# Moving the z projection, the rotary step and the g projection within the first mixer of a decoder step

**Trace summary.** One profiled execution on the slowest core, in us unless ns is written; L12 is line 12 of the kernel. 1 busy time (PEld: TensorE's weight loads), 2 busy tenths in 40 slices (PEclk: granted clock), 3 DMA queues, 4 the chain that ended last, 5 costly groups with the idle time before them and its releaser, 6 DMA issues.

```text
span 1589.3 us, 22288 instructions
## 1 busy us (share of the span) xinstructions
PE 1466.2 (92%) x9382; PEld 1014.0 (64%) x9382; DVE 472.6 (30%) x1304; ACT 201.1 (13%) x419; POOL 125.9 (8%) x155
## 2 busy tenths in 40 slices
PE   7999999999989999999988997859999998998992
PEld 5887677788758888788877874644443443443441
DVE  3345655620532211331188244220000000000003
ACT  2121122101211100000022120020000000000001
POOL 3003414200011100000010001010000000000001
PEclk9998889999999999999999996869999999999997
DMA  9743634745583985334434367537999998999962
GB/s 278 224 135 98 178 97 145 248 143 167 190 306 127 389 314 159 119 126 152 159 125 144 106 219 274 209 117 278 372 409 334 371 410 331 380 398 346 370 231 92
DMA packets 184778, 368.30 MB, mean 232 GB/s; under 512 B 9139, under 2 KB 117963, under 8 KB 184528
## 3 DMA queue, kind: packets, MB, share of 16 engines
q1 hardware_dynamic: 162600, 292.47, 51.7%
q0 software_dynamic: 19264, 71.22, 13.0%
q10 hardware_dynamic: 2816, 3.15, 0.6%
HBM read 339.12 MB, written 28.49 MB: 231 GB/s over the span
## 4 chain that ended last, share of the span: by engine, by line
PE 88%; DVE 5%; DMA 2%; issue 2%; POOL 1%; ACT 1%; ACTq 0%; POOLq 0%; SPq 0%; DVEq 0%
PE psum L874 32%; PE psum L1401 13%; PE psum L1286 10%; PE psum L1183 7%; PE psum L1407 6%; PE psum L1440 6%; PE psum L1446 3%; DVE ring L2093 1%; DMA ring<-in_cache_mem_v_dram 1%; PE psum L1250 1%; PE psum L1217 1%; PE psum L983 1%; PE psum L1418 1%; PE psum L899 1%; PE psum L1334 0%
## 5 line engine op out<-in xcount | busy, mean ns | idle before, releaser
L874 PE MATMUL psum<-hT,ring 128*128 128x264 f32 x1168 | 276.7, 400 | 1.1 <-ACT hT L1483 1.1
L874 PEld LDWEIGHTS psum<-hT,ring 128*128 128x128 f32 x1168 | 228.3, 197 | 49.1 <-issue 6.7
L874 PE MATMUL psum<-arena,ring 128*128 128x264 f32 x992 | 230.6, 396 | 9.3 <-ACT arena L1644 5.0
L874 PEld LDWEIGHTS psum<-arena,ring 128*128 128x128 f32 x992 | 193.9, 196 | 44.8 <-ACT arena L1644 5.8
L1286 PE MATMUL psum<-hT,ring 128*128 128x264 f32 x704 | 157.0, 386 | 0.0
L1286 PEld LDWEIGHTS psum<-hT,ring 128*128 128x128 f32 x704 | 133.8, 190 | 22.9
L1401 PE MATMUL psum<-ring,arena 128*64 128x384 f32 (+1 forms) x704 | 137.2, 541 | 0.0
L1757 DVE TENSOR_TENSOR arena<-psum,rstd 128x264 f32<-128x264 f32 (+3 forms) x117 | 43.9, 393 | 233.6 <-PE psum L1286 118.8
L1183 PE MATMUL psum<-ring,arena 128*128 128x256 f32 x512 | 112.8, 382 | 0.0
L1183 PEld LDWEIGHTS psum<-ring,arena 128*128 128x128 f32 x512 | 97.6, 191 | 16.3 <-issue 3.0
L1401 PEld LDWEIGHTS psum<-ring,arena 128*64 128x64 f32 x704 | 49.1, 137 | 80.0 <-issue 80.0
(11 more groups left out here) (419 smaller groups left out, 1268.4 us busy)
## 6 DMA issues: line engine op xcount, KB each, us to landing
ring<-in_moe_w_dram SPq DMA_DIRECT2D x72, 1024.0 KB, 10.4
arena<-in_moe_w_dram SPq DMA_DIRECT2D x40, 1024.0 KB, 8.2
ring<-in_moe_w_dram SPq DMA_DIRECT2D x44, 768.0 KB, 9.5
ring<-in_ffn_w_dram SPq DMA_DIRECT2D x30, 1024.0 KB, 5.4
ring<-in_w_in_even_dram SPq DMA_DIRECT2D x22, 1024.0 KB, 5.7
ring<-in_cache_mem_k_dram POOLq DMA_DIRECT2D x16, 1024.0 KB, 8.1
ring<-in_cache_mem_v_dram POOLq DMA_DIRECT2D x16, 1024.0 KB, 6.3
arena<-in_moe_w_dram SPq DMA_DIRECT2D x20, 768.0 KB, 7.3
```

Source lines behind the costliest of these rows:

```text
L874: ins = mm(outs_[m][0:mw, 0:T], wv[:, k, m * mw:(m + 1) * mw], rhs(base + k), start=(base + k == 0), stop=(kc == len(chunks) - 1 and k == ...
```

**Timings so far.**

| what | value |
| --- | --- |
| median of 3 runs | 1592.8 us (1591.06 to 1592.93) |
| profiled execution: its time, its span | 1591.06 us, 1589.3 us |
| busy TensorE matmul, weight load | 1466.2 us (92%), 1014.0 us (64%) |
| busy VectorE, ScalarE, GpSimd | 472.6 us (30%), 201.1 us (13%), 125.9 us (8%) |
| chain that ended last, TensorE and VectorE | 88% and 5% of the span |
| TensorE busy, granted clock, 180 to 200 us | 17.64 of 20 us, 0.83 |
| TensorE busy, granted clock, 200 to 220 us | 16.58 of 20 us, 0.84 |
| TensorE busy, granted clock, 260 to 280 us | 18.79 of 20 us, 0.83 |
| TensorE busy, granted clock, 320 to 340 us | 20.00 of 20 us, 1.00 |

**Task.**

```python
def even_mixer(h, pos0, conv_st, ssm_st, ret_st, w_in, conv_w, conv_b, dt_bias, a_log, d_skip, gnorm, w_out):
    ...
    z, xbc, dt, q, k, v, g = jnp.split(h @ w_in, offs, axis=-1)
    ...
    y, new_ssm = chunked_decay_scan(cm, bm, xs * dt[..., None], dt * a, ssm_st)
    y = y + d_skip.astype(F32)[:, None] * xs
    y = y.reshape(bsz, seq, SSD_D_INNER) * jax.nn.silu(z.astype(F32))
    y = rms_only(y.reshape(bsz, seq, SSD_GROUPS, -1)).reshape(bsz, seq, SSD_D_INNER) * gnorm.astype(F32)
    q = rotary(q.astype(F32).reshape(bsz, seq, RET_HEADS, RET_QK_DIM), pos)
    k = rotary(k.astype(F32).reshape(bsz, seq, RET_HEADS, RET_QK_DIM), pos) * (RET_QK_DIM ** -0.5)
    ...
    o, new_ret = chunked_decay_scan(q, k, v, log_g, ret_st)
    o = rms_only(o).reshape(bsz, seq, RET_V_WIDTH) * jax.nn.silu(g.astype(F32))
    mixed = jnp.concatenate([y, o], axis=-1).astype(h.dtype)
    return (mixed @ w_out, new_conv, new_ssm.astype(ssm_st.dtype), new_ret.astype(ret_st.dtype))
```

**Modification.** The order of work changes, not the work. In a step, z goes behind the scan's products. The eight rotary products and their VectorE half leave the steps and run together behind the normalisation of y, for which the first g block and the two sums of squares (`yss`) come earlier. The second g block goes between the rotary products and the token-major k, the third and fourth into the two retention chunks, so that none is left after sample 4; ScalarE's gate of g moves with it. GpSimd multiplies a state by its decay at the head of that sample's own turn, and no longer one sample ahead.

```diff
@@ -185,23 +185,24 @@
         if s < 3:
             g += [("bc", (s + 1) // SG, (s + 1) % SG, j) for j in range(2)]
         g += [("xb", 2 * s, 0), ("xb", 2 * s, 1)]
+        g += [("y", s // SG, s % SG)] + ([("yi", s % SG)] if s >= SG else []) + [("kv", s // SG, s % SG)]
         g += [("z", 2 * s), ("z", 2 * s + 1)]
-        g += [("y", s // SG, s % SG)] + ([("yi", s % SG)] if s >= SG else []) + [("kv", s // SG, s % SG)]
-        g += [("rot", 2 * s), ("rot", 2 * s + 1)]
         g += [("xb", 2 * s + 1, 0), ("xb", 2 * s + 1, 1)]
     g += [("yT", t) for t in range(KT)] + [("ysT",)]
-    g += [("vstok", 0), ("vstok", 1)] + [("ktok", c) for c in range(NC)]
-    g += [("g", 0), ("g", 1)] + [("vtok", c, j) for c in range(NC) for j in range(2)] + [("yss", 0), ("yss", 1)]
+    g += [("g", 0), ("g", 1), ("yss", 0), ("yss", 1)]
+    g += [("rot", i) for i in range(8)]
+    g += [("vstok", 0), ("vstok", 1), ("g", 2), ("g", 3)]
+    g += [("ktok", c) for c in range(NC)] + [("vtok", c, j) for c in range(NC) for j in range(2)]
     for c in range(NC):
         g += [("rs", c, p) for p in range(2)]
         g += [("vb", 2 * c)]
-        g += [("g", 2 + 2 * c), ("g", 3 + 2 * c)]
+        g += [("g", 4 + 2 * c), ("g", 5 + 2 * c)]
         g += [("ro", c, p) for p in range(2)]
         if c:
             g += [("ri", p) for p in range(2)]
         g += [("rkv", c)]
         g += [("vb", 2 * c + 1)]
-    g += [("vb", 2 * NC), ("g", 6), ("g", 7)] + [("vb", b) for b in range(2 * NC + 1, NB)]
+    g += [("vb", b) for b in range(2 * NC, NB)]
     g += [("oT", h) for h in range(RH)] + [("osT",), ("oss",)]
     g += memory_rows(0)
     g += lin_x("wout0", CROSS_NORM[0])
@@ -701,21 +702,15 @@
             nc.gpsimd.tensor_tensor(hT[:, :, :], hT[:, :, :], rstd[:].unsqueeze(1).to_broadcast([P, KT, T]), ALU.mult)\
                 .then_inc(sem("h_scaled"), 1)
             taken(pool, ("eab",))
-            def h_decay(b):
-
+            for b in range(NB):
                 pool.wait_ge(hsem[b % 3], 16 * (b // 3 + 1))
                 hv = hb[:, b % 3, :].rearrange("p (h v) -> p h v", h=SH)
                 nc.gpsimd.tensor_tensor(hv, hv, eab[:, b, :].unsqueeze(2).to_broadcast([P, SH, SD]), ALU.mult)\
                     .then_inc(sem("h_decayed"), 1)
-
-            h_decay(0)
-            for b in range(NB):
-                if b + 1 < NB:
-                    h_decay(b + 1)
                 if b and b + 2 < NB:
                     hload(b + 2)
                 taken(pool, ("xb", b, 1))
-                pool.dma_start(ssm_o[b], hb[:, b % 3, :].rearrange("p (h v) -> p h v", h=SH)).then_inc(hdone[b % 3], 16)
+                pool.dma_start(ssm_o[b], hv).then_inc(hdone[b % 3], 16)
 
             for g in range(SG):
                 taken(pool, ("kv", 1, g))
@@ -729,17 +724,11 @@
             full(pool, ("yss", 1))
             memload()
 
-            def r_decay(b):
-
+            for b in range(NB):
                 pool.wait_ge(rsem[b % 4], 32 * (b // 4 + 1))
                 rv = rb[:, b % 4, :].rearrange("p (c v) -> p c v", v=RV)
                 nc.gpsimd.tensor_tensor(rv, rv, const("gone").unsqueeze(2).to_broadcast([P, RH // 2, RV]), ALU.mult)\
                     .then_inc(sem("r_decayed"), 1)
-
-            r_decay(0)
-            for b in range(NB):
-                if b + 1 < NB:
-                    r_decay(b + 1)
                 if b and b + 3 < NB:
                     rload(b + 3)
                 taken(pool, ("vb", b))
@@ -1019,9 +1008,6 @@
                 if s < NC * SG - 1:
                     decay_rows(s + 1)
                 sample_x(2 * s)
-                if s == 0:
-                    pe.wait_ge(sem("h_scaled"), 1)
-                linear("z", 1, [8], h_in, first=s)
                 o = begin(("y", c, g))
                 taken(pe, ("xmaj", c, g))
                 for j in range(2):
@@ -1041,11 +1027,8 @@
                     taken(pe, ("Btok",))
                 end(("kv", c, g), mm(o, Btok[:, c, g * P:(g + 1) * P], xdtw[:, g * 512:(g + 1) * 512], start=True, stop=True))
                 if s == 0:
-                    pe.wait_ge(sem("econst_in"), 16)
-                for i in (2 * s, 2 * s + 1):
-                    o = begin(("rot", i))
-                    taken(pe, (("q", i) if i < 4 else ("k", i - 4)))
-                    end(("rot", i), mm(o[:, 0:T], const("rot"), qk[:, i, :], start=True, stop=True))
+                    pe.wait_ge(sem("h_scaled"), 1)
+                linear("z", 1, [8], h_in, first=s)
                 sample_x(2 * s + 1)
             sample_y(NB - 1)
             for c in range(NC):
@@ -1058,6 +1041,17 @@
                 end(("yT", t), ins)
             o = begin(("ysT",))
             end(("ysT",), rows_turned(o, ysr, NB, 1))
+            linear("g", 1, [8], h_in, first=0)
+            pe.wait_ge(sem("ysq_ready"), 1)
+            for g in range(SG):
+                sumsq(("yss", g), lambda k: sqb[:, 4 * g + k, :], 4, T)
+
+
+            pe.wait_ge(sem("econst_in"), 16)
+            for i in range(8):
+                o = begin(("rot", i))
+                taken(pe, (("q", i) if i < 4 else ("k", i - 4)))
+                end(("rot", i), mm(o[:, 0:T], const("rot"), qk[:, i, :], start=True, stop=True))
             for t in range(RH):
                 taken(pe, ("v", t))
             for j in range(2):
@@ -1065,22 +1059,19 @@
                 for t in range(4):
                     ins = tr(o[0:NB, t * P:(t + 1) * P], vT[:, 4 * j + t, NP:T], ident)
                 end(("vstok", j), ins)
+            linear("g", 1, [8], h_in, first=1)
             pe.wait_ge(sem("rot_done"), 8)
             for c in range(NC):
                 o = begin(("ktok", c))
                 for t in range(4):
                     ins = tr(o[:, t * P:(t + 1) * P], qk[:, 4 + t, c * P:(c + 1) * P], ident)
                 end(("ktok", c), ins)
-            linear("g", 1, [8], h_in, first=0)
             for c in range(NC):
                 for j in range(2):
                     o = begin(("vtok", c, j))
                     for t in range(4):
                         ins = tr(o[:, t * P:(t + 1) * P], vT[:, 4 * j + t, c * P:(c + 1) * P], ident)
                     end(("vtok", c, j), ins)
-            pe.wait_ge(sem("ysq_ready"), 1)
-            for g in range(SG):
-                sumsq(("yss", g), lambda k: sqb[:, 4 * g + k, :], 4, T)
 
             def sample_o(b):
 
@@ -1115,7 +1106,7 @@
                                  qk[64 * p:64 * p + 64, hh, c * P:(c + 1) * P], start=True, stop=True)
                     end(("rs", c, p), ins)
                 sample_v(2 * c)
-                linear("g", 1, [8], h_in, first=1 + c)
+                linear("g", 1, [8], h_in, first=2 + c)
                 for j in range(2):
                     taken(pe, ("vtok", c, j))
                 for p in range(2):
@@ -1145,8 +1136,6 @@
                 sample_v(2 * c + 1)
             for b in range(4, NB):
                 sample_v(b)
-                if b == 4:
-                    linear("g", 1, [8], h_in, first=3)
             sample_o(NB - 1)
             pe.wait_ge(sem("o_scaled"), NC)
             for h in range(RH):
@@ -1552,16 +1541,17 @@
             for g in range(SG):
                 full(act, ("yss", g))
                 free(("yss", g), af(rs2[:, g, :], bank(("yss", g))[:, 0:T], ACT.Sqrt, scale=1.0 / 512, bias=eps[:, 0:1]))
+            gate_out("g", 2)
             for c in range(NC):
-                gate_out("g", 2 + 2 * c)
+                gate_out("g", 4 + 2 * c)
+                if c:
+                    taken(act, ("g", RH - 1))
+                    af(zg[:, KT:, :], zg[:, KT:, :], ACT.Silu).then_inc(sem("g_ready"), 1)
                 act.wait_ge(sem("o_rows"), c + 1)
                 for h in range(RH):
                     af(junk, otok[:, c, h * P:(h + 1) * P], ACT.Square, accum_out=oms[:, c, h:h + 1]).then_inc(sem("o_squared"), 1)
                     act.wait_ge(sem("o_squared"), RH * c + h + 1)
                 af(oms[:, c, :], oms[:, c, :], ACT.Sqrt, scale=1.0 / RV, bias=eps[:, 0:1]).then_inc(sem("o_root"), 1)
-            gate_out("g", 6)
-            taken(act, ("g", RH - 1))
-            af(zg[:, KT:, :], zg[:, KT:, :], ACT.Silu).then_inc(sem("g_ready"), 1)
             act.wait_ge(sem("os_used"), NB)
             sums_out(osr, 2 * NB, RV)
             full(act, ("oss",))
@@ -1927,13 +1917,6 @@
                     step(v.tensor_tensor(hv, hv, per_head(etot[:, 8 * g:8 * g + 8], SD), ALU.mult))
                     full(dve, ("kv", 1, g))
                     free(("kv", 1, g), v.tensor_tensor(hst[:, g, :], hst[:, g, :], bank(("kv", 1, g)), ALU.add))
-                for i in (2 * s, 2 * s + 1):
-                    kind = "q" if i < 4 else "k"
-                    full(dve, ("rot", i))
-                    v.tensor_tensor(rs2[:, 0, :], qk[:, i, :], const("cos" + kind), ALU.mult)
```

(26 more changed lines are left out.)

**Predicted.** The prediction took TensorE, nearly gapless in the first mixer, as the bound, so standstills of its in-order list count. Terms -4.8 + 2.4 + 8.5 + 9 = +15 us gave 1607 us, range 1595 to 1617 us.

**Outcome.** The edit cost 1.5% of the run time.

| | before | changed |
| --- | --- | --- |
| median | 1592.87 us (1591.06 to 1592.96) | 1617.62 us (1614.21 to 1618.81) |
| ratio of the times | | 1.0154 (95% interval 1.0137 to 1.0172) |
| profiled execution: time, span | 1591.06 us, 1589.3 us | 1627.19 us, 1625.4 us |
| busy TensorE matmul | 1466.2 us | 1481.6 us |
| mean granted clock | 0.942 | 0.929 |

The changed kernel is 24.7 us slower.

A forecast was written before the change was run, and what follows sets the result against it.

The forecast's parts named there:

- a gain of 4.8 us: Scan's last two steps: TensorE's 5.8 us wait for sample updates is covered except about 1 us, gaining about 4.8 us.
- 2.4 us of new waits ahead of y: Scan steps: products y directly follow VectorE's preparation, putting 2.4 us of new TensorE waits on three steps.
- 8.5 us of standstill in the rotary block: Behind normalisation: bank waits last about 14 us, TensorE has some 5.4 us of work, so 8.5 us are lost.
- The tail: Last retention samples: store, decay and update chain stays as long, no longer hidden under the moved g block; 9 us lost.
- That nothing behind absorbs it: Program after the first mixer: it starts later by the summed +15 us, and nothing in it absorbs that delay.

**Why the prediction was right in direction and too small.**

The prediction was +15 us, to 1607 us with a range up to 1617 us; measured were +24.7 us, 1617.62 us.

**The main cause.** Most of the loss comes from the rotary block and the place of z together. With both put back and the rest of the change kept, the kernel took 1598.1 us, 19.5 of the 24.7 us less (ratio 1.0040 instead of 1.0154). With GpSimd's look-ahead put back as well it took 1593.1 us, the time of the kernel before (ratio 1.0007, interval 0.9993 to 1.0021). Each of the two moves costs most beside the other: the rotary block 1.12% where z stood behind y and 0.33% where z stood first; the place of z 0.81% beside the rotary block and nothing measurable with the rotary work in the steps.

**The step that failed: the price of the two moves, above all in the scan's steps.** For them the prediction added a gain of 4.8 us, 2.4 us of new waits ahead of y and 8.5 us of standstill in the rotary block, 6.1 us in all; putting both back took 19.5 us off. The standstill came out near its size, and the traces show the miss in the steps. The wait for the sample updates did fall from 5.8 us to 1.0 us. But the waits ahead of y measured 8.4 us, and the steps took 87.96 us instead of 82.25, where the forecast comes to about 76 (82.25 - 4.8 + 2.4, less the 4.2 us of rotary products that left). Two things were missing.

- *GpSimd's look-ahead.* The prediction never priced its removal. Without it GpSimd multiplies a state just when VectorE prepares y, and one 0.68 us product of VectorE took 4.12 us beside it. With the look-ahead alone put back that product took its usual time and the waits ahead of y fell to 1.1 us. With z ahead of y the product was slow too, but z covered it.
- *The clock.* The prediction put no price on the clock of y, yi and kv. With y directly behind the narrow products of decay and sample rows, y ran at 1.2 GHz in the first three steps and in the second half of the fourth, 3.65 us for the 1.9 us that it takes at 2.4 GHz, and yi and kv as well; the clock rose only with z. With z first, only the beginning of z ran slowly, and for the same products TensorE was busy 69.86 instead of 78.51 us in the steps. It is not an effect of the waits: two kernels with 2.1 and 2.5 us of waits in their steps, one with z behind y and one with z first, took 83.10 and 72.31 us for them.

**The rotary block: right mechanism, about the right size.** Forecast were 8.5 us of standstill of TensorE, because the seventh rotary product waits for a bank that VectorE frees only behind the normalisation, and the second g block for the sixth rotation. The waits measured 5.2 us inside the rotary products, 0.2 us behind them and 1.6 us ahead of the g block, together 7.0 us. Both sides of the sum were larger than forecast and nearly cancelled: the first rotation began 8.3 us after the first reciprocal and not 7.0, and TensorE's work meanwhile, at a mean clock of 0.69, took 7.4 us and not 5.4. The g block behind it ran 9.71 instead of 7.39 us, half of it at 1.2 GHz. With the rotary work in the steps, the stretch from the y transposes to retention fell from 41.72 to 24.23 us and the kernel to 1600.1 us. What the prediction left out is that the gain in the steps that should have paid for part of it was small: putting the rotary work back made them only 3.1 us longer with z behind y, where it had been 8.6 us with z first (72.31 to 80.91 us).

**The tail: a number near by luck, for a wrong reason.** The prediction charged 9 us to moving the last g block ahead, with a chain of store, decay and update that "stays as long". TensorE's waits behind retention's updates did rise by 7.4 us, from 3.2 to 10.6. But putting that block back changed nothing measurable (1615.5 us, ratio 1.0140 beside 1.0154), and with z, the rotary work and the look-ahead put back and only the g blocks and the normalisation left in their new places, nothing measurable was lost (1593.1 us). The chain did not stay as long: in the kernel before a decay waited for the update two samples earlier, afterwards for the one just before, 3.86 us from update to update in the tail. Putting the look-ahead back shortened retention by 5.7 us in both pairs of traces that differ in it alone, and the time by 5.0 us in the pair with z and the rotary work put back. The 10.11 us that the moved block took before were also no measure of its price, since its first 4.4 us ran at a granted clock of 0.50; in four of the kernels here both g blocks of retention took 7.39 us.

**That nothing behind absorbs it** is neither confirmed nor contradicted closely: from the next layer's first product to the end the traces of the two kernels took 1296.5 and 1301.1 us, and those of all eight kernels 1292.8 to 1301.1 us, with the same work. What makes this stretch vary is not settled.

**What stays open.** That the two moves cost so much more together than apart is measured, and the stretches show where (the steps gain less, the block and the last g block lose more, at a lower clock), but no run held the clock fixed, so the share of the clock in the 24.7 us is not measured. Nor does what the clock costs in the steps always reach the time: with the rotary work in the steps, they took 91.08 us with z behind y and 80.91 us with z first in the traces, and yet the two kernels took 1600.1 and 1598.1 us. The place of the first g blocks and of the normalisation was not tried by itself.

**What to carry to other kernels.**

Price moved products at the clock of the new place, not of the old one: here z, the long dense product behind the narrow ones, lost 1.4 to 2.2 us a step to the slow clock in the kernels where it stood first; y, yi and kv, put between them, lost 3.0 us a step in the changed kernel, and z still 0.7. Before moving elementwise work off a step, look at what it shares with the next wait: eight short rotations behind a normalisation on the same engine became a chain that held the banks. And a look-ahead on an engine that is 8% busy was worth 5.0 us here, where moving a whole g block was worth nothing measurable: it shortens a chain, and it keeps two engines from meeting in the same memory just ahead of a wait.

**What the runs showed of the hardware.**

- A VectorE product with both inputs in the on-chip buffer took 4.12 instead of 0.68 us while GpSimd multiplied a state in it, and a difference of eight columns 1.50 instead of 0.17 us. In all five kernels without GpSimd's look-ahead the pair of products in the last step took 4.0 to 4.7 us, in the three with it 1.28 us.
- The granted clock stayed at 0.50 through sixteen y products and the kv products behind them (5.3 us of gapless work) in the kernel with the look-ahead, and rose within the dense z product that followed.
